# Products of the identity in three gaps at the end of each layer's attention

**Profile.** How to read it: one execution, slowest core, us unless ns; L and a number is a source line. 1 busy time by engine, 2 the same in 40 slices (tenths; PEclk the granted TensorE clock), 3 DMA queues, 4 the chain that set the end, 5 groups by cost and what they waited for, 6 DMA issues and landing times. The chain is left out here.

```text
span 1700.3 us, 22867 instructions
## 1 busy us (share of the span) xinstructions
PE 1543.8 (91%) x9455; PEld 1304.7 (77%) x9455; DVE 1016.6 (60%) x1264; ACT 789.8 (46%) x1143; POOL 236.5 (14%) x337
## 2 busy tenths in 40 slices
PE   4988899999988899998989898999979899999996
PEld 4977789998977789997987786677868766666664
DVE  6668676666664664445464445773333666666666
ACT  3554565455464565444532312223201476666662
POOL 6530100001340000002880002200002000000000
PEclk9998899999998899999999998799879999999998
DMA  9945278686570165554442131102204289999982
GB/s 347 306 180 199 82 254 290 229 276 207 192 245 25 43 206 199 184 186 140 127 146 75 32 105 50 50 26 87 87 26 169 84 338 340 339 348 343 342 306 89
DMA packets 134589, 310.39 MB, mean 183 GB/s; under 512 B 6239, under 2 KB 99766, under 8 KB 114902
## 3 DMA queue, kind: packets, MB, share of 16 engines
q1 hardware_dynamic: 130326, 299.18, 50.1%
q0 software_dynamic: 3584, 8.71, 2.0%
q10 hardware_dynamic: 576, 1.05, 0.2%
HBM read 307.87 MB, written 1.05 MB: 182 GB/s over the span
## 5 line engine op out<-in xcount | busy, mean ns | idle before, releaser
L338 DVE TENSOR_TENSOR mlp_weights_lo<-weights,mlp_weights_hi 128x2048 fp32r<-128x2048 f32 x64 | 146.4, 2291 | 67.2 <-ACT mlp_weights_hi L328 66.3
L3637 DVE TENSOR_TENSOR expert_pair_lo<-weights,expert_pair_hi 128x2048 fp32r<-128x2048 f32 x53 | 119.8, 2290 | 64.1 <-ACT expert_pair_hi L3628 64.1
L262 PE MATMUL bank<-mlp_in_hi,mlp_weights_hi 128*128 128x256 f32 x512 | 145.0, 283 | 3.1 <-DVE mlp_in_lo L722 3.1
L328 ACT ACTIVATE mlp_weights_hi<-weights 128x2048 fp32r<-128x2048 f32 x64 | 121.9, 1908 | 54.7 <-issue 44.8
L264 PE MATMUL bank<-mlp_in_hi,mlp_weights_lo 128*128 128x256 f32 x512 | 144.9, 283 | 0.0
L263 PE MATMUL bank<-mlp_in_lo,mlp_weights_hi 128*128 128x256 f32 x512 | 144.9, 283 | 0.0
L262 PE MATMUL bank<-expert_pair_hi,x_block_hi 128*128 128x512 f32 x280 | 113.9, 407 | 1.9 <-issue 1.9
L264 PE MATMUL bank<-expert_pair_hi,x_block_lo 128*128 128x512 f32 x280 | 110.3, 394 | 0.0
L263 PE MATMUL bank<-expert_pair_lo,x_block_hi 128*128 128x512 f32 x280 | 110.1, 393 | 0.0
L2185 PE MATMUL bank<-hT,weights 128*128 128x256 f32 x384 | 97.6, 412 | 6.2 <-ACT s_gates L2206 5.2
L262 PEld LDWEIGHTS bank<-mlp_in_hi,mlp_weights_hi 128*128 128x128 f32 x512 | 98.2, 192 | 4.5 <-issue 3.5
(11 more groups left out here) (757 smaller groups left out, 3976.7 us busy)
## 6 DMA issues: line engine op xcount, KB each, us to landing
weights<-in_w_ada SPq DMA_DIRECT2D x48, 1024.0 KB, 5.2
weights<-in_w_in SPq DMA_DIRECT2D x45, 1024.0 KB, 5.4
weights<-in_expert_w_gate SPq DMA_DIRECT2D x35, 1024.0 KB, 4.9
weights<-in_w_up SPq DMA_DIRECT2D x32, 1024.0 KB, 5.5
weights<-in_w_down SPq DMA_DIRECT2D x32, 1024.0 KB, 5.2
weights<-in_expert_w_up SPq DMA_DIRECT2D x18, 1024.0 KB, 6.1
weights<-in_expert_w_down SPq DMA_DIRECT2D x18, 1024.0 KB, 6.8
expert_raw<-in_expert_w_up SPq DMA_DIRECT2D x17, 1024.0 KB, 6.1
```

The costliest lines, as they stand in the source:

```text
L262: pe.e.matmul(out, lhsT[0], rhs[0], start=start, stop=False)
L328: act.e.activation(self.of(n)[0], ring.view(name), ACT.Copy).then_inc(*act.mark(*self.key, "high", n))
L338: dve.e.tensor_tensor(lo, ring.view(name), hi.bitcast(F32), SUB).then_inc(*dve.mark(*self.key, "low", n))
L3637: dve.e.tensor_tensor(pair[1][:, :, part], expert_raw(s, kind, n), pair[0][:, :, part].bitcast(F32), SUB).then_inc(*dve.mark("expert", "lo ...
```

**Timings so far.**

- median of 3 runs: 1702.05 us (1702.04 to 1709.67)
- the profiled execution's own time: 1701.53 us
- its span in the profile: 1700.3 us
- mean granted TensorE clock: 0.948 of full speed
- TensorE products (PE) busy: 1543.8 us, 91% of the span
- VectorE (DVE) busy: 1016.6 us, 60%
- ScalarE (ACT) busy: 789.8 us, 46%

**Computes.**

```python
def _hybrid_mixer(h, ...):
    proj = h @ w_in
    ...
    y_a = _diff_attention(a_q, a_k, a_v, lam, subln_g, lambda_init)   # ends in an RMS norm per head
    y_b = _mla(b_cq, b_ckv, b_kr, cos, sin, ...)
    y_c = _mamba2(c_z, c_xbc, c_dt, ...)                               # ends in an RMS norm per group
    return jnp.concatenate([y_a, y_b, y_c], axis=-1) @ w_out

for l in range(DEPTH):                                                 # DEPTH = 2
    ...
    x = x + g_m * _rmsnorm(y, norm_g[l, 1])
    h = _rmsnorm(x, norm_g[l, 2]) * (1.0 + sc_f) + sh_f
    y = _sq_relu_mlp(h, w_up[l], w_down[l])
    x = x + g_f * _rmsnorm(y, norm_g[l, 3])
```

**Change tried.** TensorE multiplies the identity by itself, into a PSUM bank whose content has been read, 15 times after the last product of the attention branches, 6 times after the first transposes, and 4 times after the second. Nobody reads these results. It happens in both layers.

```diff
 def branch_norms_tensor(c, s, l):
+    yield from c.diff.pe.wait_ge("yT", l, "latent")
+    keep_going(c, c.diff.pe, c.latent_banks.of("latent out", l), 15)
     yield from c.diff.pe.wait_ge("diff y", l, TT - 1)
     yield from row_transposes_tensor(c, c.diff.pe, c.diff_banks, s.work[:, :, 0:256], 2, "diff yT", l)
+    keep_going(c, c.diff.pe, c.latent_banks.of("latent out", l), 6)
     for t in range(TT):
         for g in range(2):
             yield from c.ssm.pe.wait_ge("ssm y", l, t, g)
...
         yield from weave(state_space_tensor(c, s, l), diff_tensor(c, s, l), latent_tensor(c, s, l), ada)
         yield from branch_norms_tensor(c, s, l)
+        keep_going(c, c.diff.pe, c.latent_banks.of("latent out", l), 4)
         yield from meet(c, "tensor", l, "ada", *ATTENTION)
```

**Estimate beforehand.** VectorE and ScalarE were taken to bound the gaps, TensorE's halved clock the work behind. Plain products (2.8 and 2.4 us) and transposes (0.9 us per layer), less 0.5 us, gave 1702.05 - 6.5 = 1695.5 us, range 1692.0 to 1701.0 us.

**Effect.** New time over old: 0.997, so close to no change.

Over 20 runs of each kernel the median fell from 1708.88 us (1701.98 to 1713.81) to 1703.36 us (1695.56 to 1708.14). The ratio is 0.997, with a 95% interval of 0.9956 to 0.9984: a gain of 0.16 to 0.44%, that is 2.7 to 7.5 us; the medians differ by 5.5 us. The profiled execution took 1700.13 us. The median of the kernel before is now 6.8 us above the 1702.05 us of its first three runs; the prediction had subtracted from the latter.

The account below looks back on a forecast made before the run.

Parts of the forecast that it names:

- The sum: Behind the gaps: plain products save 2.8 us (layer 0) and 2.4 us (layer 1), eight transposes about 0.9 us per layer; 7.0 us.
- handovers: A deduction of some 0.5 us from the 7.0 us saved in both layers.
- the 6.94 us: Forecast time of 32 records of the output projection's plain products at full clock, twice the 3.47 us of 16.
- No added product delayed a real one: In the three gaps of each layer, 15, 6 and 4 products need 3.5, 1.4 and 0.9 us; no real product waits.
- moves earlier by as much: What follows the output projection's products is paced by TensorE, so it starts earlier by the whole saving, 6.5 us.
- 1702.05 - 6.5: Whole kernel: time before the change, 1702.05 us, minus the 6.5 us saving gives 1695.5 us.
- The strongest way to the other side: Clock falls anyway: first fifteen take 7.0 us, transposes come 1 to 3 us late per layer; near 1706 us, no chance given.

**Why the mechanism was right and the time was not.**

**The main cause of the gain is TensorE's clock at the end of each layer's attention.** Before the change the granted clock fell to 0.50 (1.2 GHz) in the first of three waits there and stayed low into the work behind them; with the change it stayed at 1.00 (2.4 GHz). The work behind the waits is what gets faster. In layer 0 and layer 1 the eight transposes with the copies behind them take 0.9 us less each, and the plain products of the output projection 2.6 and 2.2 us less. The stretch from the attention's last products to the first split product went from 21.50 and 21.07 us to 17.99 us in both layers, 6.59 us in all, and repeated within 0.01 us in a second profile of each kernel. With products of 8 columns in the same places, TensorE was busy without a break in the records, the clock was at 0.50 all the same, and the stretches took 23.63 and 21.95 us; so it is the clock, and not the mere presence of instructions, that wins the time.

**The sum held.** It said 7.0 us, less 0.5 us for handovers: 6.5 us. The traces show 6.59 us in the two stretches, and 6.9 us from the first of them to the end. That it came so close is partly luck: the 9.78 and 9.35 us of the plain products came from the timeline, but the 6.94 us set against them from the chain of waits, which gives 16 such records 3.47 us where the timeline gives the same 16 3.62 us. The plain products took 7.14 us in the timeline with the change, so each layer won 0.2 us less there than forecast, and the 0.5 us taken off for handovers, for which no row was given, made up for it. No added product delayed a real one, as forecast: 15, 6 and 4 products took 3.57, 1.50 and 1.06 us and left 0.91, 0.69 and 0.27 us of the waits. The medians of the 20 runs of each kernel differ by 5.5 us, with an interval of 2.7 to 7.5 us that holds the sum. That what follows "moves earlier by as much" held too, as far as the traces go: the 361.6 us between the layers' stretches and the 1120 us behind the second are the same within 0.4 us in the profiles of the two kernels.

**The step that failed is the level, "1702.05 - 6.5".** It took the median of three runs, two of which lay at the bottom of what this kernel does, for its typical time. Over 20 runs its median is 1708.88 us, between 1701.98 and 1713.81 us. With the sum as predicted, that gives 1702.4 us; the measured median is 1703.36 us, and the range given, 1692.0 to 1701.0 us, ended below both. Of the 20 runs only three lie below 1704.7 us, and two of those were among the first three: bad luck. But the three runs themselves showed the warning: 1702.04, 1702.05 and 1709.67 us.

**Where the spread comes from.** The profiles show two places, neither touched by the change. Ahead of the first stretch the same instructions took 175.47 us in the first, lucky profile of before and 180.05 us in its second one, 181.07 us with the change; the mean granted clock there was 0.95, 0.91 and 0.91. And in a run with only the ten products of the two later waits, the part from the second stretch to the first products from `expert_hT` in the second block took 6.1 us longer than with the change; in 100 us of it the clock was 0.93 instead of 0.97 in the same instructions. In the first place the difference shows plainly around the products of `w_dt`, early in the first layer, which have 8 columns. Their line of the timeline, first of before, then of the change:

```profile
58.25 3.63 PE L820 MATMUL bank<-w_dt,hT 128*128 128x8 f32 x32
```

```profile
59.53 4.82 PE L820 MATMUL bank<-w_dt,hT 128*128 128x8 f32 x32
```

The window from 60 to 70 us in the same two profiles (busy time and records of TensorE, its weight loads, VectorE, ScalarE and GpSimd, then granted clock, DMA share, GB/s):

```profile
60.00:70.00 10.00, 10.00 (x88) 10.00 (x88) 5.62 (x4) 7.78 (x12) 5.34 (x6) 1.00 0.97 330
```

```profile
60.00:70.00 10.00, 10.00 (x61) 10.00 (x61) 4.65 (x3) 6.87 (x13) 5.29 (x6) 0.66 0.83 289
```

TensorE is busy 10.00 of 10 us in both, yet the clock is 1.00 in one and 0.66 in the other, and 88 records become 61. Of seven profiles (two of each kernel and three of kernels with another fill), the three that reach the first stretch by 178.5 us show 1.00 in this window, and the four that reach it at 180.05 us or later show 0.66. The Trainium skill, "TensorE: Matmul & The Clock Gate", Part 1 (The HAM clock gate), says that the activity monitor behind the clock runs freely and isn't reset when a kernel starts, so that the same kernel shows different numbers of slow products from run to run. The traces agree in the effect (mean clocks of 0.91 to 0.95 in identical work); the monitor itself they don't show, and that its phase is the cause here is argued, not shown.

**What the prediction did not ask** is which gap matters. It treated the three alike, as what the clock needs. With the 15 products of the longest gap alone the stretches took 20.95 and 20.72 us, 0.9 us won of 6.59: the clock fell later, and the plain products still took 9.86 us in layer 1. With the 6 and 4 products of the two shorter gaps alone they took 18.60 and 18.88 us, 5.1 us won: the clock fell in the first gap and was back for the second transposes. On top of those ten, the first fifteen are worth 1.5 us, as they keep the six at full speed and so the eight transposes in time: without the fifteen these began 0.6 and 0.8 us later in the stretch.

**The strongest way to the other side**, that the clock falls all the same and the time ends near 1706 us, did not come about: the clock was 1.00 throughout both stretches in two profiles.

**What to carry to other kernels.**

Where TensorE waits short times again and again ahead of a long stretch of products, look at the granted clock of that stretch, and fill first the waits nearest to it (here they carried 5.1 of 6.59 us), with products as wide as those that held the clock here (128 columns; 8 columns did not), few enough to end before the real work is ready. Before a change of some 0.4% is predicted or judged as a time, look at the spread of the kernel's own runs: where it is 12 us, three runs don't give the level, and a stretch that the spread does not touch, cut at the same instructions in two traces, tells 6 us plainly: here it repeated within 0.01 us.

**What the runs showed of the hardware that was not expected.**

- Busy in the records and a full clock are two things: with products of 8 columns TensorE was busy 2.90 of 2.90 us at a granted clock of 0.50, and from 60 to 70 us of the program with the change it was busy 10.00 of 10 us at 0.66. The profile models where a product ends, so busy is what the records say.
- The granted clock came back while TensorE ran at half speed: it was 0.50 from 566.5 to 570.0 us, when four transposes and nearly all of six products ran in the run with only the two later waits filled, and 0.95 in the 2.3 us behind.
- Transposes run at the granted clock as other products do: eight took 1.94 us at 0.50 and 1.06 us at 1.00.
- One kernel's time moves by 12 us in 1709 us on one core (1701.98 to 1713.81 us over 20 runs). Up to 5.6 us of that appeared ahead of the first attention's end and 6.1 us in the second block of one profile, in both places at a lower mean clock.
